# Attention probabilities multiplied by their reciprocal sum on VectorE instead of GpSimd

### What does this kernel compute?

```
x = x + 0.5 * swiglu(rmsnorm(x), ...)
h = rmsnorm(x);  glu_a, glu_b, q, k, v, g_conv, g_attn = split(h @ w_in)
conv_out = silu(layernorm(depthwise_conv(glu_a * sigmoid(glu_b)))) @ w_proj
# attention: sliding window of 128, 16 query heads, 4 kv heads, a sink per head
scores = where(allowed, q @ k.T * HEAD_DIM ** -0.5, NEG_INF)
m = maximum(max(scores), sink)
p = exp(scores - m)
probs = p / (sum(p) + exp(sink - m))        # the division that the change moves
attn_out = (probs @ v) @ w_o
x = x + (sigmoid(g_conv) * conv_out + sigmoid(g_attn) * attn_out) @ w_out
x = x + 0.5 * swiglu(rmsnorm(x), ...);  out = rmsnorm(x)
```

### What was edited?

The multiplication of the exponentials by the reciprocal of their sum, with a bf16 result, is issued by VectorE directly behind the reciprocal, in the late part of the slot. It waits for the reciprocal through the same semaphore as before, and signals the same one. GpSimd has no work left in the late part.

```diff
 # VectorE, late part of the slot
                         V_.reciprocal(out=m[:, 2, :], in_=m[:, 1, :]).then_inc(*done("rc", sc))
+                        E.wait_ge("rc", at["rc", sc])
+                        free(P.p, sc)
+                        tt(out=Pr[P.p.slot[sc]][:], in0=S[P.s.slot[sc]][:, :, 0:128],
+                           in1=m[:, 2, :].rearrange("p (h k) -> p h k", k=1).to_broadcast([128, 4, 128]), op=ALU.mult).then_inc(
+                            *done("pn", sc))
 # GpSimd
-                elif kind == "am":
-                    g, k = s[1:]
-                    if 0 <= k - 1 < NU:
-                        sc = ("sc", g, k - 1)
-                        m = sm[P.sm.slot[sc]]
-                        E.wait_ge("rc", at["rc", sc])
-                        free(P.p, sc)
-                        tt(out=Pr[P.p.slot[sc]][:], in0=S[P.s.slot[sc]][:, :, 0:128],
-                           in1=m[:, 2, :].rearrange("p (h k) -> p h k", k=1).to_broadcast([128, 4, 128]), op=ALU.mult).then_inc(
-                            *done("pn", sc))
```

### What does the profiler show before the change?

How to read it: one execution, slowest core, us unless ns; L and a number is a source line. 1 busy time by engine, 2 the same in 40 slices (tenths; PEclk the granted TensorE clock), 3 DMA queues, 4 the chain that set the end, 5 groups by cost and what they waited for, 6 DMA issues and landing times.

```text
span 1671.4 us, 26727 instructions; the slowest of 8 cores (1667.8 to 1671.4 us)
## 1 busy us (share of the span) xinstructions
PE 1590.6 (95%) x8945; PEld 746.3 (45%) x9108; DVE 637.3 (38%) x1113; ACT 565.6 (34%) x1283; POOL 506.4 (30%) x645
## 2 busy tenths in 40 slices
PE   5899999899899999999999999999989999999997
PEld 2445555444344444444444444444434444444444
DVE  2342212555457633221334421154445864311114
ACT  2322112356565633111222211135556573311112
POOL 1000023346635543000330001334663554300032
PEclk9999999999999999999999999999999999999999
DMA  8454232597776777654459433359777677754343
GB/s 161 98 92 70 44 61 47 95 183 156 146 126 115 124 121 113 122 110 78 70 84 208 79 64 52 65 101 180 154 146 125 103 128 123 113 91 73 53 69 110
DMA packets 77203, 177.83 MB, mean 106 GB/s; under 512 B 9872, under 2 KB 32656, under 8 KB 77072
## 3 DMA queue, kind: packets, MB, share of 16 engines
q0 software_dynamic: 41616, 135.48, 49.8%
q1 hardware_dynamic: 34768, 39.55, 8.9%
q10 hardware_dynamic: 688, 1.09, 0.3%
HBM read 298.70 MB, written 12.85 MB: 186 GB/s over the span
## 4 chain that ended last, share of the span: by engine, by line
PE 85%; DVE 6%; issue 4%; ACT 3%; DMA 1%; POOL 1%; DVEq 0%; ACTq 0%; SPq 0%; POOLq 0%
PE pj L780 53%; PE pj L823 18%; PE pj L935 4%; PE pj L862 3%; PE pj L944 2%; DVE xn L1121 1%; PE pv_ps L898 1%; PE sc_ps L916 1%; ACT S L1053 1%; PE pt_ps L881 1%; DMA wt<-wall 1%; DVE TM L1222 1%; DMA XS<-xt 1%; DVE z L1213 1%; DVE X L1118 1%
## 5 line engine op out<-in xcount | busy, mean ns | idle before, releaser
L780 PE MATMUL pj<-xn,wt 128*128 128x512 bf16 (+1 forms) x4553 | 944.2, 364 | 24.6 <-DVE xn L1121 9.3
L780 PEld LDWEIGHTS pj<-xn,wt 128*128 128x128 bf16 x4656 | 433.0, 98 | 522.0 <-issue 56.2
L823 PE MATMUL pj<-H,wt 128*128 128x512 bf16 (+2 forms) x1598 | 315.2, 356 | 1.6
L1128 DVE TENSOR_TENSOR H<-tmp,pj 128x512 bf16<-128x512 f32 (+1 forms) x198 | 127.2, 642 | 462.8 <-PE pj L780 421.3
L1272 POOL DMA_DIRECT2D wt<-wall x206 | 114.3, 556 | 508.4 <-PE pj L780 434.2
L983 ACT ACTIVATE tmp<-pj 128x512 f32<-128x512 f32 (+1 forms) x198 | 110.7, 561 | 461.8 <-PE pj L780 461.6
L823 PEld LDWEIGHTS pj<-H,wt 128*128 128x128 bf16 x1628 | 151.8, 98 | 163.2 <-issue 2.3
L1289 POOL TENSOR_TENSOR acc<-acc,tmp 128x512 f32<-128x512 f32 (+1 forms) x85 | 107.4, 1264 | 209.5 <-ACT tmp L994 204.7
L994 ACT ACTIVATE tmp<-X 128x512 f32<-128x512 f32 (+1 forms) x86 | 53.2, 619 | 255.8 <-DVE X L1140 255.8
L1053 ACT ACTIVATE S<-S,sm 128x129 f32<-128x129 f32 x256 | 99.6, 394 | 49.6 <-DVE sm L1244 49.4
L1339 POOL TENSOR_TENSOR P<-S,sm 128x512 bf16<-128x512 f32 x64 | 66.9, 1046 | 119.5 <-DVE sm L1249 93.8
(11 more groups left out here) (134 smaller groups left out, 1172.5 us busy)
## 6 DMA issues: line engine op xcount, KB each, us to landing
wt<-wall POOLq DMA_DIRECT2D x206, 512.0 KB, 6.6
wt<-wd POOLq DMA_DIRECT2D x64, 352.0 KB, 4.4
RR<-ush SPq DMA_DIRECT2D x128, 135.0 KB, 5.9
XS<-xt SPq DMA_DIRECT2D x14, 512.0 KB, 7.5
outT<-X SPq DMA_DIRECT2D x24, 256.0 KB, 5.8
ush<-uT SPq DMA_DIRECT2D x32, 128.0 KB, 4.6
wt<-w POOLq DMA_DIRECT2D x16, 256.0 KB, 5.1
outT<-X SPq DMA_DIRECT2D x16, 128.0 KB, 2.3
```

What stands on the lines that cost most here:

```text
L780: i = mm(out[:, 0:n], lhsT=w[:, kc, sub * 128:sub * 128 + 128], rhs=xn[:, kc, c0:c0 + n], start=kc == 0, stop=kc == 7)
L823: i = mm(ps_pj(s)[:, 0:n], lhsT=d_view(block, g)[:, j, :], rhs=H[:, fc, c0:c0 + n], start=fc == 0, stop=fc == NFC - 1)
L1128: tt(out=H[:, fc, c0:c0 + n], in0=tmp[P.tmp.slot[s]][:, 0:n], in1=ps_pj(s + ("u",))[:, 0:n], op=ALU.mult).then_inc(*done("h", s))
```

### How long did it take before?

| | |
|---|---|
| median of 3 runs (1673.06 to 1674.11) | 1673.27 us |
| profiled execution, its own time | 1672.81 us |
| its span on the slowest core | 1671.4 us |
| PE busy | 1590.6 us, 95% |
| DVE busy | 637.3 us, 38% |
| ACT busy | 565.6 us, 34% |
| POOL busy | 506.4 us, 30% |
| chain that ended last | PE 85%, DVE 6%, issue 4%, ACT 3%, DMA 1%, POOL 1% |

### What did the forecast say?

TensorE was taken to bound the kernel. From 1673.3 us, 2 us of GpSimd relief came off, 2 us for masking waits and 2 us for VectorE's backlog were added: near 1675 us, range 1666 to 1682.

### What happened to the run time?

Change in run time: +0.44%.

| | before | changed |
|---|---|---|
| median | 1673.27 us | 1681.12 us |
| profiled execution, its span | 1671.4 us | 1678.2 us |
| DVE busy | 637.3 us | 685.5 us |
| POOL busy | 506.4 us | 445.2 us |

The ratio of the times is 1.0044, with a 95% interval of 1.0028 to 1.0060: 7.4 us slower, 4.7 to 10.0 us. Ratios here leave disturbed executions out, so they differ a little from the quotient of the medians.

The account below looks back on a forecast made before the run.

Parts of the forecast that it names:

- What bounds the kernel: Whole kernel: TensorE bounds it, busy 1590.6 of 1671.4 us; its waits for operands VectorE or GpSimd still owes count.
- The price of one product: On VectorE, behind each slot's reciprocal: 0.7 to 0.86 us for each of 64 multiplications, 45 to 55 us in all.
- GpSimd gives back little: TensorE's two rotary-sum waits, 5.4 us: 0 to 2 us gain, 1 us more from earlier score tiles; summed as 2.
- More waits of TensorE for VectorE's masking of transposes: Next slot's masking, 9 waits, 8.7 us before: 0.7 us more each, 6 us if none absorbed; 2 us counted.
- What the product costs behind the saturated stretch: Behind the burst of slots: VectorE's backlog shifts 2.5 us, TensorE has slack; 1 us per group, 2 us counted.
- The rival that the kernel gets faster: Late rotary sums: earlier GpSimd delivery removes both stalls and the clock's dip, about 1664 us; faster by over 0.2%: 0.27.

### Why was the prediction right or wrong?

**The main cause.** The kernel became 0.44% slower, 7.4 us, since the product stood in VectorE's queue directly behind the reciprocal and ahead of the evictions on which ScalarE's next exponentials wait. With the same product issued behind those evictions, and a third score buffer, the kernel took 1671.32 us (ratio 0.9989, 0.9980 to 0.9998); with that buffer alone it took 1679.95 us (1.0044). The difference, 0.55% or 9 us, is the price of the place. In the changed kernel the chain of work that ended last ran round a ring: reciprocal, product, eviction of X (a projection's result added to the residual), exponentials, score copy, selection, reciprocal.

**What bounds the kernel: right.** The prediction read TensorE as the bound, with the end set by what VectorE and GpSimd still owe it. TensorE's idle time went from 80.8 to 90.3 us in the profiled executions.

**The price of one product: right, in part by luck.** It was put at 0.7 to 0.86 us and measured 0.851 us; 45 to 55 us in all, measured 54.5 us. The upper figure was read from a VectorE operation that took 0.857 us in the kernel before and 0.777 us in the changed one. The measured mean is a mixture: 0.693 us for products that met no addition or multiplication of GpSimd, 1.086 us for those that did.

**GpSimd gives back little: right.** The prediction saw no moved product in the queue ahead of the first late rotary sum and counted 2 us of gain in all. TensorE's wait for these sums went from 5.4 to 4.9 us. Compared by the start of the same ScalarE operations, the changed kernel lost 7.6 us in two stretches (527 to 631 us and 1330 to 1437 us) and was 6.3 us behind at the end, so it came out 1.3 us ahead elsewhere; what of that GpSimd's relief gave was not isolated.

**More waits of TensorE for VectorE's masking of transposes: about right.** 2 us were counted, and the wait grew by 1.6 us, from 8.7 to 10.3 us.

**What the product costs behind the saturated stretch: the term that failed.** The prediction looked at the 20 us in which VectorE is over 90% busy, took the products before it as a shift of its backlog, and priced what TensorE feels at 1 us per token group. For the slots behind that stretch it had no term but the waits for the masking of transposes. By position the saturated stretch cost 0.3 us (506 to 527 us) and 0.4 us in the second group. The loss came behind it, 4.2 and 3.4 us in the last 12 attention units of each group, where VectorE was busy 31.3 of 40 us (520 to 560 us). Of the 4.2 us, 3.1 us fell into the 21 us in which evictions of X stand between the slots. With the product on VectorE only for the first 16 of the 32 units of each group the kernel took 1671.42 us (0.9988), no slower than before. That run had the four products just ahead of the saturated stretch back on GpSimd too, so it does not price the backlog; the positions do.

The prediction priced capacity. What was short was time between dependent steps: reciprocal, eviction, square, exponentials, score copy, selection and maximum form a ring through the in-order queues of VectorE and ScalarE. The product lengthened its turns by 0.34 us in the mean (5.20 to 5.54 us over 11 turns), and the one that grew most from 5.04 to 6.25 us. The total of near 1675 us was therefore 6 us too low, though within the range of 1666 to 1682 us. The way it went had the smaller chance: slower by over 0.2% was given 0.30, within 0.2% was given 0.43.

**The rival that the kernel gets faster, to about 1664 us, because both rotary stalls vanish and the clock's dip behind them: wrong.** The stalls stayed at 4.9 us. The dip stayed too: TensorE's granted clock fell to a mean of 0.83 to 0.91 of full speed in at least one of the stretches 440 to 450 us and 450 to 460 us on all eight cores, in both kernels.

**GpSimd now waiting for VectorE was not it either.** In the changed kernel GpSimd copies the sinks into a score tile only once VectorE's product has freed it. With a third score buffer, which lets that copy go ahead, nothing came back (1679.95 us). And with the product left on GpSimd and only an extra multiplication of 0.756 us on VectorE, the kernel was as slow (1683.09 us, 1.0055).

**A general preference that misled here.** The Trainium skill (GPSIMD Engine Reference, Engine selection) sends an elementwise operation on a tile to VectorE, GpSimd being about 2x slower with two inputs. In this case the operation did get faster, 1.046 to 0.851 us, and the kernel slower, since the 1.046 us were spent off the ring. GpSimd was the slower engine here, but by 1.2 times, and by 1.5 times against the 0.693 us of the products that GpSimd did not disturb. The pace of the single operation did not decide.

### What carries over to other kernels?

Price an operation moved to another engine by what stands behind it in that engine's queue, and not by the engine's busy share alone: find the next instruction there that another engine waits for, and follow it until the chain comes back to the same place. If it comes back, time added ahead of that instruction is paid in the turns in which this chain ends last, even at 78% busy. Here a product of 0.85 us added 0.34 us a turn in the mean. Then look for a place behind that instruction. Here the same product cost 0.44% directly behind the reciprocal, about 1.7% ahead of the selection (against the reciprocal alone moved there), and nothing behind the evictions, with a third score buffer.

### What did the runs show of the hardware?

VectorE and GpSimd slowed each other. Over the eight cores of the changed kernel, the 304 products during which GpSimd ran no multiplication or addition took 0.693 us, and the other 208 took 1.086 us in the mean. By the Trainium skill (SBUF — State Buffer, SBUF: two separate sides) a VectorE operation with two inputs in SBUF and a GpSimd operation that reads SBUF compete for a port pair that whichever starts first holds for its whole length. The traces agree that each slows the other; that the port is held for the whole length was not tested. With the extra VectorE multiplication started just ahead of GpSimd's product, that product went from 1.046 to 1.256 us, and in the changed kernel, with the product gone from GpSimd, VectorE's normalisation of X by line 1121 went from 0.857 to 0.777 us without any change of its own. In the kernel before, the 80 of these operations that ran beside GpSimd's product took 1.261 us, over the eight cores, and the other 432 took 0.782 us in the mean.

Moving the 0.17 us reciprocal ahead of the selection made the kernel before 0.23% faster (0.9977, 0.9966 to 0.9987), about 3.9 us, with 64 reciprocals of 0.17 us, 10.8 us in all. Which waits those 3.9 us came from was not followed up: the ring is shorter by it, 58.0 instead of 59.1 us over 11 turns, but GpSimd's product also gets its operand sooner.
